# A hybrid decoder layer in three-pass fp32: conformer taps and line copies moved from DVE to ACT and POOL, prefix tokens loaded earlier, squares summed as a tree

## The chip, the cores and the metric

One Trainium2 chip, all eight cores, one program. The metric is the device time in microseconds of the slowest core. Every core works on 64 of the 512 prompt tokens with 384 tokens ahead of them (for the recurrent state and the convolutions), and on one of eight decode sequences of four tokens. Weights are read whole by each core.

## What is computed

One layer of a hybrid decoder. `h = rmsnorm(x)`; `proj = h @ w_in` is split into seven parts. Three mixers run beside each other and are merged with sigmoid gates:

```
ga = a1 * sigmoid(a2);  ca = dwconv31(ga);  y_a = silu(layernorm(ca)) @ conf_w_out
xbc = silu(dwconv4(xbc)); y_ssd = ssd(x, softplus(dt), B, C, state) + d*x
y_b = rmsnorm(y_ssd * silu(z)) @ ssm_w_out
y_c = (gelu(u) * chunk_spatial(layernorm(gelu(v)))) @ gmlp_w_out
x = x + (g0*y_a + g1*y_b + g2*y_c) @ w_o
ag, av = split(rmsnorm(x) @ ffn_w_up)
x = x + (silu(dwconv3(ag)) * av) @ ffn_w_down;   y = rmsnorm(x)
```

`dwconvN` is a causal depthwise convolution of N taps. All data are float32; the new states of the convolutions and of the recurrence are outputs too.

## The kernel before

**Units.** All weight matrices are cut into blocks of 128x512, in the order of use, and four blocks make a unit of 1 MB: 75 units. Units 0-1 are a2, 2-3 a1, 4-5 bc, 6-9 xs, 10-11 v, 12-13 u, 14-17 z, 18-29 the gates, 30-37 the three output projections, 38-41 w_o, 42-63 the eleven up tiles (two units each), 64-74 down. Each float32 product is done in three passes: a value is split into hi (its fp32r rounding) and lo (the rest), and PE sums hi x hi, hi x lo and lo x hi. So for every unit SP loads it (`unit`, L354), ACT makes hi (`split_hi`, one copy of 128x2048, L492), DVE makes lo in two halves (`split_lo`, L306, two subtractions of 128x1024), and PE does 4 x 3 matmuls of 512 columns (L876). The stationary side, activations by channel, is split the same way in small tensors (xs_main, xs_pre, br, hid).

**Slots.** Every engine runs its own hand-written order. `slots` goes through slots -2 to 75; in slot u an engine first splits weights up to unit ahead(u), then does the steps that its plan lists for slot u. PE does unit u and then its steps. ahead(u) is u + HI - 1, with HI = 5 places in the ring of hi parts (one less at four units whose weights are held for the prefix, and hand-set for slots up to 4). ACT waits for PE's use of unit u - HI before it writes hi of unit u. The raw and lo rings have seven places, from unit 26 on nine. All engines are in order: a step that waits holds up all that is behind it.

**Start (slots -2 to 5).** SP loads parameters, x_main (the core's own 128 tokens), unit 0, constants, units 1 to 3, w_dt, x_pre (390 prefix tokens, 1.56 MB), units 4 to 6, small tensors, and then the rest. x_main is scaled and split block by block. The squares of x_main and x_pre are summed over the eight channel blocks by one strided reduction each (L1172). PE sums them over channels with a product by ones (`sum_main`, `sum_prefix`, L923 to L930); ACT takes the root, DVE the reciprocal. `project_dt` (L936, L938) is a plain float32 product of w_dt with all tokens. After units 5, 7, 9 and 11 PE multiplies the held weights with the prefix (`held_product`, L902): 2, 4, 4 and 1 groups of 24 matmuls.

**Conformer convolution.** 31 taps over 100 columns for four channel blocks. Blocks 0 to 2 are on DVE, one instruction a tap (L1284), placed in slots by TAPS_DVE; block 3 on POOL, a product (L408) and an add (L410) a tap, placed by TAPS_POOL; slots 7 and 9 of DVE have five taps behind each short convolution besides. The last tap is done in two pieces. POOL's plan has besides: line_starts(2) in slot 9 (waits for the first four short convolutions), seg_rhs in slot 15 (L448, waits for all twelve short convolutions, whose lines lie in the same memory), mask_c and mask_ws in slot 16 (L455, L427). TAPS steps are appended behind the other steps of their slot. In slot 21 PE does state sums, the token mix and `turn_ca` (L1070), which waits for all four blocks; DVE's `stats_c` (slot 22, L1294) reads what it writes.

**ConvFFN.** For each up tile t that ends with unit e: ACT scales the rows (`up_rows`, slot e, L764), PE transposes them (slot e+1, L916), DVE copies the gate half into lines (L1498, L1499), does three taps for each of two channel blocks (L1504, L1506; slot e+2), ACT does silu (L770, slot e+3), DVE multiplies (L1520, L1521; slot e+3), ACT makes hi (L774) and DVE lo (L1527) of the hidden values (slot e+4), which the down product needs.

## Time and profile before

| | us |
|---|---|
| median of 3 runs (lowest, highest) | 382.2 (381.97, 384.73) |
| the profiled execution's own time | 382.67 |
| its span on the slowest core (core 4) | 380.8 |
| spans of the eight cores | 377.3 to 380.8 |

The span goes from the first to the last instruction of the slowest core; the rest of the time lies around it. Times below are us from the span's start on core 4. PE is TensorE (its matmuls' ends are modelled), PEld its weight loads, DVE VectorE, ACT ScalarE, POOL GpSimd, SP SyncE. "Idle before" is the time in which the engine had nothing to run ahead of an instruction, with what ended it.

### The profile page before, as it was taken

The numbers are of one execution on the slowest core, as the hardware profiler recorded it, in microseconds if no ns is written. First come the engines' busy times: TensorE is split into PE (matmuls) and PEld (weight loads), VectorE is DVE, ScalarE is ACT, GpSimd is POOL, SyncE is SP. The second block draws the span as 40 slices with busy tenths as digits, with TensorE's granted clock in tenths as the row PEclk, the third lists the DMA queues.
The fourth block names the chain that finished last, engine by engine and source line by source line (L and its number), as shares of the span: only waits on it lengthen the run. The fifth ranks groups of instructions, "written<-read, shape, count | busy, mean of one in ns | idle before, by whom it ended". The sixth has DMA issues, their size and how long they took to land.

```text
span 380.8 us, 4336 instructions; the slowest of 8 cores (377.3 to 380.8 us)
## 1 busy us (share of the span) xinstructions
PE 321.7 (84%) x1475; PEld 217.9 (57%) x1475; DVE 334.7 (88%) x570; ACT 230.1 (60%) x265; POOL 66.2 (17%) x90
## 2 busy tenths in 40 slices
PE   0598779989999993988989899599879998999892
PEld 0473678988998651555645455255545554555461
DVE  2767994998898999999999989996999999999963
ACT  4679725526437796565496439354667868676911
POOL 0000178816870006200001500000000000000010
PEclk9999869998999997899999989789989999999997
DMA  7998932405005499539997667879969999898001
GB/s 197 322 323 283 344 124 93 147 0 220 3 0 225 152 306 345 200 111 307 312 365 287 219 233 273 292 250 314 326 223 303 302 327 351 298 313 317 5 2 30
DMA packets 15717, 86.12 MB, mean 226 GB/s; under 512 B 2524, under 2 KB 4916, under 8 KB 6025
## 3 DMA queue, kind: packets, MB, share of 16 engines
q1 hardware_dynamic: 14200, 82.56, 64.5%
q10 hardware_dynamic: 1495, 3.28, 2.7%
q8 instruction: 12, 0.20, 0.2%
q14 instruction: 10, 0.08, 0.1%
HBM read 84.22 MB, written 1.61 MB: 225 GB/s over the span
## 4 chain that ended last, share of the span: by engine, by line
DVE 55%; PE 24%; issue 8%; ACT 6%; DMA 5%; SPq 1%; DVEq 0%; ACTq 0%
DVE w_lo L306 25%; PE ps L876 12%; PE ps L902 10%; DMA w_raw<-in_weights 5%; DVE more_lo L306 4%; ACT w_hi_part L492 4%; DVE cscr L1276 3%; DVE work L1506 3%; DVE ca L1284 2%; DVE work L1504 1%; DVE xs_pre L1185 1%; DVE tok L1333 1%; DVE cscr L1172 1%; ACT xc L555 1%; DVE rstd_b L1176 1%
## 5 line engine op out<-in xcount | busy, mean ns | idle before, releaser
L306 DVE TENSOR_TENSOR w_lo<-w_raw,w_hi_part 128x1024 fp32r<-128x1024 f32 x126 | 150.8, 1245 | 9.8 <-ACT w_hi_part L492 9.7
L492 ACT ACTIVATE w_hi_part<-w_raw 128x2048 fp32r<-128x2048 f32 x63 | 119.0, 1905 | 19.6 <-DMA w_raw<-in_weights 9.2
L876 PE MATMUL ps<-w_hi_part,xs_main 128*70 128x512 f32 (+1 forms) x240 | 81.7, 423 | 14.4 <-DVE w_lo L306 14.4
L876 PE MATMUL ps<-w_hi_part,br 128*70 128x512 f32 x272 | 89.9, 413 | 1.4 <-issue 1.1
L876 PEld LDWEIGHTS ps<-w_hi_part,xs_main 128*70 128x70 f32 (+1 forms) x240 | 39.7, 170 | 32.3 <-issue 16.0
L876 PEld LDWEIGHTS ps<-w_hi_part,br 128*70 128x70 f32 x272 | 38.2, 146 | 26.8 <-issue 6.7
L902 PE MATMUL ps<-xs_pre,w_hi_part 128*128 128x390 f32 x160 | 43.9, 357 | 5.5 <-DVE xs_pre L1185 4.1
L876 PE MATMUL ps<-w_lo,xs_main 128*70 128x512 f32 (+1 forms) x112 | 45.8, 409 | 0.0
L876 PE MATMUL ps<-w_lo,br 128*70 128x512 f32 x104 | 43.0, 414 | 0.0
L902 PEld LDWEIGHTS ps<-xs_pre,w_hi_part 128*128 128x128 f32 x160 | 31.0, 200 | 6.4 <-issue 4.4
L306 DVE TENSOR_TENSOR more_lo<-more_raw,w_hi_part 128x1024 fp32r<-128x1024 f32 x24 | 28.2, 1217 | 2.2 <-ACT w_hi_part L492 2.2
L876 PE MATMUL ps<-w_hi_part,hid 128*70 128x512 f32 x88 | 27.5, 394 | 1.2 <-ACT w_hi_part L492 1.2
L902 PE MATMUL ps<-xs_pre,w_lo 128*128 128x390 f32 x80 | 28.3, 353 | 0.0
L492 ACT ACTIVATE w_hi_part<-more_raw 128x2048 fp32r<-128x2048 f32 x12 | 22.6, 1903 | 5.3 <-PE ps L876 3.9
L1276 DVE SCALAR_TENSOR_TENSOR cscr<-work,params,cscr 128x521 f32<-128x521 f32 (+1 forms) x36 | 24.6, 687 | 0.9
L408 POOL TENSOR_SCALAR tap_product<-line_a,params 128x100 f32<-128x100 f32 (+2 forms) x31 | 24.5, 790 | 2.9
L471 POOL TENSOR_TENSOR cscr<-cscr,work 70x512 f32<-70x512 f32 x1 | 1.3, 1291 | 133.9 <-DVE stats L1390 133.9
L1284 DVE SCALAR_TENSOR_TENSOR ca<-line_a,params,ca 128x100 f32<-128x100 f32 (+1 forms) x93 | 24.5, 330 | 0.0
L876 PEld LDWEIGHTS ps<-w_lo,xs_main 128*70 128x70 f32 (+1 forms) x112 | 19.3, 172 | 8.4
L644 ACT ACTIVATE xc<-cscr 128x448 f32<-128x448 f32 x10 | 5.8, 577 | 25.9 <-DVE cscr L1276 25.9
L876 PEld LDWEIGHTS ps<-w_lo,br 128*70 128x70 f32 x104 | 15.4, 148 | 10.3 <-issue 1.5
L1010 PE MATMUL ps<-tok,b_tok 112*128 112x512 f32 x16 | 9.7, 737 | 9.8 <-DVE tok L1333 9.8
(225 smaller groups left out, 423.6 us busy)
## 6 DMA issues: line engine op xcount, KB each, us to landing
w_raw<-in_weights SPq DMA_DIRECT2D x63, 1024.0 KB, 7.5
more_raw<-in_weights SPq DMA_DIRECT2D x12, 1024.0 KB, 7.0
work<-in_x_pre SPq DMA_DIRECT2D x1, 1560.0 KB, 21.2
gates<-in_b_gate ACTq DMA_DIRECT2D x1, 840.0 KB
rows<-in_rows SPq DMA_DIRECT2D x1, 536.0 KB, 20.2
work<-in_x_main SPq DMA_DIRECT2D x1, 512.0 KB, 5.8
b_tok<-in_state_ssm ACTq DMA_DIRECT2D x1, 512.0 KB, 10.6
out_ssm_p<-h_pre ACTq DMA_DIRECT2D x1, 512.0 KB, 2.8
```

The source lines that it names most:

```text
L306: e.tensor_tensor(w_part(u, 1)[:, part], raw(u)[:, part], w_part(u, 0)[:, part].bitcast(F32), ALU.subtract).then_inc(w_lo_done, 1)
L408: n = mark(pool.tensor_scalar(tap_product[:, 0:src.shape[-1]], src, w, None, ALU.mult))
L492: act.activation(w_part(u, 0), raw(u), ACT.Copy).then_inc(w_hi, 1)
L555: act.activation(sq_pre, work[:, :, 0:PRE], ACT.Square).then_inc(sem("sq"), 1)
L644: act.activation(xc[:, b], cv[:, 0:START], ACT.Silu)
L876: mm = pe.matmul(acc[a][0:lhs.shape[-1]], lhs, w_part(u, wp)[:, j * BANK:(j + 1) * BANK], start=(k == 0 and n == 0), stop=(k == KBLOCKS[na ...
L902: mm = pe.matmul(pre[a][:, 0:PRE], w_part(v, wp)[:, c0:c0 + P], xs_pre[:, k, xp], start=(k == 0 and n == 0), stop=(k == KD - 1 and n == 2))
L1010: pe.matmul(st[g], b_tok[0:ST, t, g * STATE:(g + 1) * STATE], tok[0:ST, (0, 3)[q % 2]], start=(t == 0), stop=(t == STILES - 1)).then_inc(s ...
L1172: dve.tensor_reduce(dst, src.rearrange("p k n -> p n k"), SUM_X, ALU.add).then_inc(sem(done), 1)
L1276: dve.scalar_tensor_tensor(out=cv, in0=work[:, CONV_LINE[i], lo_ + t:n + t], scalar=param("ssm_w", b * SKW + t), in1=cv, op0=ALU.mult, op1 ...
L1284: return dve.scalar_tensor_tensor(out=dst, in0=src, scalar=w, in1=own, op0=ALU.mult, op1=ALU.add)
L1506: ins_ = dve.scalar_tensor_tensor(out=cv, in0=ln[:, r, k:k + n_f], scalar=w, in1=cv, op0=ALU.mult, op1=ALU.add)
```

## The change

- Two of the four conformer blocks go to POOL instead of one: DVE loses 31 taps, POOL gets 31. The tables say in which slots; what a slot lists beyond the taps that are left has no effect. POOL's product buffer becomes two in turn.
- In the ConvFFN the two line copies and the first tap of each block go from DVE to ACT (`lines_f`, slot e+2).
- w_dt and x_pre are loaded behind the constants, ahead of unit 1. x_main is scaled by DVE into a plain copy xs_f, split by one ACT copy and one DVE subtraction for all eight blocks. Squares are summed by three adds. The steps of the first slots are reordered on ACT, PE and DVE; w_dt is scaled by one instruction.
- The ring of hi parts has four places, so ahead(u) is u + 3.
- Plain float32 copies of the stationary tensors are kept (xs_f, br_f with 16 blocks, hid_f whole), two of them by extra ACT copies (`f32_of`, of gm and, twice, of the mixed rows). final_g moves to z_sb. Waits for scr between two halves go, as br_f has room for both.
- A table SPLIT_BLOCKS says how many blocks of a unit are split; the others would be multiplied unsplit from raw weights. It is 4 for all units, so every block is done in three passes as before.

The core of the diff (the block order, the waits of PE for renamed semaphores and the unused plain path are left out):

```diff
     END[_name] = _i // UB
-RAW, HI = 7, 5
+RAW, HI = 7, 4
...
 CONV_LINE = (0, 1, 2, 3, 4, 5, 6, 7, 0, 1, 2, 3)
-CONF_DVE, CONF_POOL = (0, 1, 2), (3,)
-TAPS_DVE = {6: 9, 8: 12, 10: 9, 14: 3, 16: 6, 19: 6, 20: 3 * CKW}
-TAPS_POOL = {6: 4, 7: 8, 8: 4, 9: 8, 10: CKW}
+CONF_DVE, CONF_POOL = (0, 1), (2, 3)
+TAPS_DVE = {6: 6, 8: 8, 10: 6, 14: 2, 16: 4, 19: 4, 20: 2 * CKW}
+TAPS_POOL = {6: 6, 7: 10, 8: 4, 9: 10, 10: 10, 16: 2 * CKW}
...
         w_hi_part = sb("w_hi_part", [P, HI, UB * BANK], F32R)
+        xs_f = sb("xs_f", [P, KD, P])
+        br_f = sb("br_f", [P, 16, R])
...
             load(consts[:, :], ins["consts"], "consts_landed")
+            load(w_dt[:, :, :], ins["w_dt"], "w_dt_landed")
+            load(work[:, :, 0:PRE], ins["x_pre"], "x_pre_landed")
...
             unit(3)
-            load(w_dt[:, :, :], ins["w_dt"], "w_dt_landed")
-            load(work[:, :, 0:PRE], ins["x_pre"], "x_pre_landed")
...
+            turn_of = [0]
...
                 pool.wait_ge(sem("pool_chain"), own_at)
-                n = mark(pool.tensor_scalar(tap_product[:, 0:src.shape[-1]], src, w, None, ALU.mult))
+                turn_of[0] += 1
+                product = tap_product[:, turn_of[0] % 2, 0:src.shape[-1]]
+                n = mark(pool.tensor_scalar(product, src, w, None, ALU.mult))
                 pool.wait_ge(sem("pool_chain"), n)
-                return pool.tensor_tensor(dst, tap_product[:, 0:src.shape[-1]], own, ALU.add)
+                return pool.tensor_tensor(dst, product, own, ALU.add)
...
+            def f32_of(src, at_, ready, count, done):
...
+                act.wait_ge(sem(ready), count)
+                act.activation(br_f[:, at_:at_ + 4], src, ACT.Copy).then_inc(sem(done), 1)
...
+            def hi_gm():
+                f32_of(by_block(pre[0], R), 0, "gm_turned", 1, "gm_f")
+                hi_of(by_block(pre[0], R), 0, "gm_turned", 1, "gm_hi")
...
+            def lines_f(t):
+                act.wait_ge(sem("f_turned"), t + 1)
+                if t == 0:
+                    act.wait_ge(sem("line_f_start"), 2)
+                src = by_block(tr[t % 2], R)
+                ln = line_f[:, UPB * t:UPB * (t + 1)]
+                act.activation(ln[:, :, FKW - 1:FKW - 1 + NP_], src[:, 0:UPB, 0:NP_], ACT.Copy).then_inc(sem("line_f"), 1)
+                act.activation(ln[:, :, LINE_F - TS:], src[:, 0:UPB, NP_:R], ACT.Copy).then_inc(sem("line_f"), 1)
+                act.wait_ge(sem("line_f"), 2 * (t + 1))
+                if t >= 2:
+                    act.wait_ge(sem("f_hid"), t - 1)
+                for r in range(UPB):
+                    act.activation(cv_f[:, t % 2, r], ln[:, r, 0:n_f], ACT.Copy,
+                                   scale=param("ffn_w", (UPB * t + r) * FKW)).then_inc(sem("f_first"), 1)
...
             plan = {
-                -2: [copy_table, x_main], -1: [squares_main], 1: [root_main, sigmoid_a], 2: [squares_prefix],
-                3: [lambda: x_prefix(0), root_prefix, lambda: x_prefix(1)], 5: [lines_a, raw_x(0)], 6: [dt_exp, store_a, store_line_a, lambda: store_x(0)],
+                -2: [copy_table, x_main], -1: [squares_main, root_main, squares_prefix],
+                1: [lambda: x_prefix(0), root_prefix, lambda: x_prefix(1), sigmoid_a], 5: [lines_a, raw_x(0)], 6: [dt_exp, store_a, store_line_a, lambda: store_x(0)],
...
                 early = t == len(up_end) - 1
+                plan.setdefault(e + 2 - early, []).append(lambda t=t: lines_f(t))
...
             plan = {
-                0: [sum_main], 3: [project_dt, sum_prefix], 4: [turn_ga], 5: [turn_dt], 6: [turn_x(0)], 7: [cumulate],
+                0: [sum_main, project_dt], 1: [sum_prefix], 4: [turn_ga], 5: [turn_dt], 6: [turn_x(0)], 7: [cumulate],
...
+            def gained_main():
+                dve.wait_ge(sem("params_landed"), 16)
+                dve.wait_ge(sem("x_main_landed"), 16)
+                for k in (0, 4):
+                    g = params[:, PARAM_AT["norm1_g"] + k:PARAM_AT["norm1_g"] + k + 4].unsqueeze(2).to_broadcast([P, 4, P])
+                    dve.tensor_tensor(xs_f[:, k:k + 4], work[:, k:k + 4, PRE:PRE + P], g, ALU.mult).then_inc(sem("x_gain"), 1)
...
             def x_lo_main():
-                for k in range(KD):
-                    dve.wait_ge(sem("x_hi"), k + 1)
-                    dve.scalar_tensor_tensor(out=xs_main[:, k, 1], in0=work[:, k, PRE:PRE + P], scalar=param("norm1_g", k),
-                                             in1=xs_main[:, k, 0].bitcast(F32), op0=ALU.mult, op1=ALU.subtract)\
-                        .then_inc(sem("x_lo"), 1)
+                dve.wait_ge(sem("x_gain"), 2)
+                dve.wait_ge(sem("x_hi"), 1)
+                dve.tensor_tensor(xs_main[:, :, 1], xs_f[:, :, :], xs_main[:, :, 0].bitcast(F32), ALU.subtract)\
+                    .then_inc(sem("x_lo"), 1)
...
                 dve.wait_ge(sem(ready), count)
-                dve.tensor_reduce(dst, src.rearrange("p k n -> p n k"), SUM_X, ALU.add).then_inc(sem(done), 1)
+                link(dve.tensor_tensor(src[:, 0:4], src[:, 0:4], src[:, 4:8], ALU.add))
+                link(dve.tensor_tensor(src[:, 0:2], src[:, 0:2], src[:, 2:4], ALU.add))
+                dve.tensor_tensor(dst, src[:, 0], src[:, 1], ALU.add).then_inc(sem(done), 1)
...
                 for k in range(4 * half, 4 * half + 4):
-                    dve.wait_ge(sem("x_hi"), KD + k + 1)
+                    dve.wait_ge(sem("x_hi"), 1 + k + 1)
...
                 dve.wait_ge(sem("w_dt_landed"), 16)
-                for k in range(KD):
-                    ins_ = dve.tensor_scalar(w_dt[:, k], w_dt[:, k], param("norm1_g", k), None, ALU.mult)
-                ins_.then_inc(sem("w_dt"), 1)
+                g = params[:, PARAM_AT["norm1_g"]:PARAM_AT["norm1_g"] + KD].unsqueeze(2).to_broadcast([P, KD, HEADS])
+                dve.tensor_tensor(w_dt[:, :, :], w_dt[:, :, :], g, ALU.mult).then_inc(sem("w_dt"), 1)
...
-                dve.wait_ge(sem("f_turned"), t + 1)
-                if t == 0:
-                    dve.wait_ge(sem("line_f_start"), 2)
-                if t >= 2:
-                    dve.wait_ge(sem("f_hid"), t - 1)
-                src = by_block(tr[t % 2], R)
+                dve.wait_ge(sem("f_first"), UPB * (t + 1))
                 ln = line_f[:, UPB * t:UPB * (t + 1)]
-                dve.tensor_copy(ln[:, :, FKW - 1:FKW - 1 + NP_], src[:, 0:UPB, 0:NP_])
-                link(dve.tensor_copy(ln[:, :, LINE_F - TS:], src[:, 0:UPB, NP_:R]))
-                for k in range(FKW):
+                for k in range(1, FKW):
                     for r in range(UPB):
-                        w, cv = param("ffn_w", (UPB * t + r) * FKW + k), cv_f[:, t % 2, r]
-                        if k == 0:
-                            ins_ = dve.tensor_scalar(cv, ln[:, r, 0:n_f], w, None, ALU.mult)
-                        else:
-                            ins_ = dve.scalar_tensor_tensor(out=cv, in0=ln[:, r, k:k + n_f], scalar=w, in1=cv,
-                                                            op0=ALU.mult, op1=ALU.add)
+                        cv = cv_f[:, t % 2, r]
+                        ins_ = dve.scalar_tensor_tensor(out=cv, in0=ln[:, r, k:k + n_f], scalar=param("ffn_w", (UPB * t + r) * FKW + k),
+                                                        in1=cv, op0=ALU.mult, op1=ALU.add)
...
             plan = {
-                -2: [x_lo_main], -1: [lambda: sum_blocks(sq_main, ssq[:, PRE:], "sq", 1, "ssq")],
-                1: [rstd_main], 2: [gain_dt, lambda: sum_blocks(sq_pre, ssq[:, 0:PRE], "sq", 2, "ssq")],
-                3: [glu, lambda: x_lo_prefix(0), rstd_prefix, dt_rows, lambda: x_lo_prefix(1)], 5: [lambda: [prefix_lines(pi) for pi in (0, 1)], dt_input], 6: [softplus],
+                -2: [gained_main, gain_dt], -1: [lambda: sum_blocks(sq_main, ssq[:, PRE:], "sq", 1, "ssq"), x_lo_main, rstd_main],
+                1: [lambda: sum_blocks(sq_pre, ssq[:, 0:PRE], "sq", 2, "ssq"), lambda: x_lo_prefix(0), rstd_prefix, dt_rows,
+                    lambda: x_lo_prefix(1)],
+                3: [glu], 5: [lambda: [prefix_lines(pi) for pi in (0, 1)], dt_input], 6: [softplus],
...
```

## Rows read from the trace of the kernel before

**Rows 1.** the page: busy us, share, instructions; then the chain's shares by engine
```profile
PE 321.7 (84%) x1475; PEld 217.9 (57%) x1475; DVE 334.7 (88%) x570; ACT 230.1 (60%) x265; POOL 66.2 (17%) x90
...
DVE 55%; PE 24%; issue 8%; ACT 6%; DMA 5%; SPq 1%; DVEq 0%; ACTq 0%
```

**Rows 2.** stretches: length, busy of PE, PEld, DVE, ACT, POOL, clock, DMA
```profile
280.00:340.00 60.00, 54.99 (x253) 32.47 (x252) 58.67 (x130) 45.87 (x52) 0.00 (x0) 0.97 0.91 306
340.00:374.00 34.00, 31.70 (x138) 18.38 (x136) 27.89 (x49) 19.27 (x20) 1.29 (x1) 1.00 0.32 112
```

**Rows 3.** waits of POOL: line, releaser, total us, times, longest
```profile
POOL work L448 <- DVE cscr L1276: 32.8, 1, 32.8
```

**Rows 4.** groups of DVE by shape: count, busy us, mean ns, idle before
```profile
L306 DVE TENSOR_TENSOR w_lo<-w_raw,w_hi_part 128x1024 fp32r<-128x1024 f32 x126 | 150.8, 1245 | 9.8 <-ACT w_hi_part L492 9.7
...
L1172 DVE TENSOR_REDUCE cscr<-xc 128x390 f32<-128x3120 f32 x1 | 5.6, 5626 | 2.9 <-ACT xc L555 2.9
...
L1504 DVE TENSOR_SCALAR work<-work,params 128x72 f32<-128x72 f32 x22 | 4.7, 255 | 0.4
...
L1498 DVE COPY work<-ps 128x132 f32<-128x132 f32 x11 | 3.2, 287 | 0.0
...
L1499 DVE COPY work<-ps 128x8 f32<-128x8 f32 x11 | 1.7, 154 | 0.0
```

**Rows 5.** groups of ACT by shape
```profile
L770 ACT ACTIVATE work<-work,params 128x72 f32<-128x72 f32 x22 | 6.6, 348 | 15.9 <-DVE work L1506 15.9
...
L646 ACT ACTIVATE xs<-cscr 128x4 f32<-128x4 f32 x12 | 2.3, 189 | 0.0
```

**Rows 6.** timeline of PE, start: start us, us, what, idle before
```profile
13.70 1.19 PE L876 MATMUL ps<-w_hi_part,xs_main 128*128 128x512 f32 x2 [13.70 <-DVE w_lo L306]
...
28.17 5.41 PE L936 MATMUL ps<-work,w_dt 128*16 128x390 f32 x16
...
49.75 0.99 PE L902 MATMUL ps<-xs_pre,w_hi_part 128*128 128x390 f32 x2 [4.05 <-DVE xs_pre L1185]
```

**Rows 7.** timeline of POOL, taps and masks
```profile
57.22 0.55 POOL L408 TENSOR_SCALAR tap_product<-line_a,params 128x100 f32<-128x100 f32 x1
...
58.35 0.54 POOL L408 TENSOR_SCALAR tap_product<-line_a,params 128x100 f32<-128x100 f32 x1
...
64.53 1.19 POOL L410 TENSOR_TENSOR ca<-tap_product,ca 128x100 f32<-128x100 f32 x1
65.82 2.44 POOL L408 TENSOR_SCALAR tap_product<-line_a,params 128x100 f32<-128x100 f32 x1
68.34 1.06 POOL L410 TENSOR_TENSOR ca<-tap_product,ca 128x100 f32<-128x100 f32 x1
...
146.24 2.97 POOL L448 TENSOR_TENSOR work<-small,consts 70x1120 f32<-70x1120 f32 x1 [32.85 <-DVE cscr L1276]
...
150.54 4.51 POOL L427 TENSOR_TENSOR wst<-wst,consts 128x280 f32<-128x280 f32 x2
```

**Rows 8.** timeline of DVE, in several stretches
```profile
64.24 4.91 DVE L306 TENSOR_TENSOR w_lo<-w_raw,w_hi_part 128x1024 fp32r<-128x1024 f32 x4 [1.44 <-ACT w_hi_part L492]
...
79.94 1.25 DVE L1284 SCALAR_TENSOR_TENSOR ca<-line_a,params,ca 128x100 f32<-128x100 f32 x5
...
104.17 1.64 DVE L1284 SCALAR_TENSOR_TENSOR ca<-line_a,params,ca 128x100 f32<-128x100 f32 x5
...
203.75 4.62 DVE L306 TENSOR_TENSOR w_lo<-w_raw,w_hi_part 128x1024 fp32r<-128x1024 f32 x4
...
308.64 2.36 DVE L306 TENSOR_TENSOR w_lo<-w_raw,w_hi_part 128x1024 fp32r<-128x1024 f32 x2
...
315.49 2.36 DVE L306 TENSOR_TENSOR w_lo<-w_raw,w_hi_part 128x1024 fp32r<-128x1024 f32 x2
```

**Rows 9.** timeline of PE, the transposition of ca
```profile
180.62 0.60 PE L1070 MATMUL ps<-consts,ca 128*70 128x128 f32 x4
```

**Rows 10.** the chain of waits, its last long piece
```profile
356.99 16.83 PE ps L876 x72
```

More of the change, by code:

```diff
@@ L131, with parts @@
 PLAIN = [u for u in range(UNITS) if u not in ENDING and u + 1 not in HELD]
+SPLIT_BLOCKS = [4] * UNITS
+assert len(SPLIT_BLOCKS) == UNITS
+SPLIT_UNITS = [u for u in range(UNITS) if SPLIT_BLOCKS[u]]
+def parts(u):
+    s = SPLIT_BLOCKS[u]
+    return {0: [], 1: [(3, 4)], 2: [(2, 4)], 3: [(1, 3), (3, 4)], 4: [(0, 2), (2, 4)]}[s]
+HI_COUNT = [sum(1 for v in SPLIT_UNITS if v <= u) for u in range(UNITS)]
+HI_SLOT = [(HI_COUNT[u] - 1) % HI for u in range(UNITS)]
+HI_LAST = [SPLIT_UNITS[HI_COUNT[u] - 1 - HI] if SPLIT_BLOCKS[u] and HI_COUNT[u] > HI else None for u in range(UNITS)]
+LO_BEFORE = [sum(len(parts(v)) for v in range(u)) for u in range(UNITS)]
 STARTING = {-2: -1, -1: 0, 0: 1, 1: 3, 2: 3, 3: 5, 4: 7}
@@ L740, in hi_scaled @@
             def hi_scaled(h, ready, at_, done):
-                hi_of(by_block(scr, R), at_, ready, h + 1, done)
+                hi_of(br_f[:, at_:at_ + 4], at_, ready, h + 1, done)
             def hi_y():
```

151 lines of the change are left out of this document (83 added, 68 removed).

## Prediction

> **What bounds the kernel now.** I read the busy shares first [rows 1]: DVE is busy 88% of the span and PE 84%, POOL 17%, ACT 60%. PE's share is modelled, so I asked stage by stage. From 280 to 340 DVE is busy 58.67 of 60 us [rows 2], and the chain of waits puts 55% on DVE against 24% on PE [rows 1]. From some 120 us to 357 us DVE is the engine that sets the pace, half of it with the low parts of the weights: 126 instructions of 1.25 us and 24 more [rows 4]; only the last 72 matmuls, 16.83 us from 356.99, are PE's own [rows 10]. So what leaves DVE between 120 and 357 us is gained, unless it comes back as a wait. POOL looks free: its waits show 32.8 us in which it stands before its mask product, for the end of the last short convolution on DVE [rows 3]. The change gives POOL 31 taps more, so the question is where in time its idle stretches lie.
>
> **The path to the transposition of the conformer rows.** This is where POOL's result is needed. PE transposes ca70 (L1070) in slot 21, at 180.62 [rows 9], and it is in order: nothing behind it runs until all four channel blocks are done. Before, POOL's one block was ready some 67 us ahead of that.
>
> Now POOL has two blocks: 62 taps, each a product and an add. 6+10+4+10+10 = 40 of them are placed in slots 6 to 10, 22 in slot 16, behind seg_rhs (slot 15), mask_c and mask_ws. A clean tap pair costs 1.13 us (57.22 to 58.35 [rows 7]). The first 40 fit: they begin at about 53 and 90 us (20 and 20), at 1.1 to 1.5 us each, and end near 120. Then POOL stands idle as before, because seg_rhs overwrites memory of the convolution lines and waits for all 36 conv instructions. It began at 146.24 and mask_ws ended at 150.54 + 4.51 = 155.05 [rows 7]. What does the change do to that start? Two things:
> - The start of the kernel. The first product of PE, at 13.70 [rows 6], now waits for one low part of all eight blocks, which DVE makes behind the sum of squares: about 17.2, so +3.5. DVE then waits for the root, which needs PE's first unit (4.9 us) and its sum: DVE idles some 6 us. The projection of dt (5.41 us [rows 6] and 1.9) moves before unit 1, where PE had time. The squares' sum falls from 5.63 [rows 4] to an estimated 3.2: three adds of 1560, 780 and 390 elements, at the 1.15 us per 1024 at which L306 instructions follow each other, with 0.1 to 0.2 each for the link. But it moves ahead of units 4 and 5, and its sum blocks PE before unit 2. Walking the orders through, the prefix's low parts are done at 46 instead of 49.6, while unit 5 follows at 54.7: the held products begin at about 54.7, not 49.75 [rows 6]. There PE came from 4.05 us of idling and took 0.99 us for two matmuls [rows 6], 0.52 some 6 us later; now it comes to them busy, so 48 matmuls take 8.6 us and not 11.5. At the third prefix line, DVE's step at 77.2, I get 78.2: +1.0. Bounds: -4 (if unit 0's late start is absorbed) to +5.
> - Ten DVE taps fewer by slot 10 (2.4 us). They lie partly where PE is the bound, and POOL, now busy all through, slows DVE: five taps took 1.25 us with POOL idle and 1.64 with POOL at work [rows 8]. I count these against each other.
> So seg_rhs starts at about 147.3 and the masks end at 156.3 (152 to 160).
>
> From there 22 taps, with four last pieces for two blocks, are 24 pairs, of which the short ones are cheaper: 23.3 x 1.13 = 26.3 us clean. Even clean they end at 182.6. PE would be there by 177: DVE has no conformer taps left after slot 14, so 5 us of DVE work are gone from slots 16, 19 and 20. But clean they are not. While DVE makes low parts of weights, POOL nearly stands: from 64.53 to 69.40 it finished three instructions (1.19, 2.44, 1.06 us [rows 7]), which clean take 0.40, 0.53 and 0.40 and with their gaps 1.7 us, while DVE did four L306 in 4.91 us instead of 4.62 [rows 8]. That is a pace of 0.34. The second mask_ws product shows it as well: the pair took 4.51 [rows 7], one of the two nearly all of it. From 156.3 DVE runs seven units of low parts (16.3 us) and 3.6 us of other tensor operations from SBUF, in some 28 us; then it too stops, because stats_c needs the transposed rows. By that time, 184, POOL has done 19.5 x 0.34 + 8.2 = 14.8 of its 26.3. The remaining 11.5 run clean: the transposition comes at **195.5**, not at 180.6.
>
> The Trainium skill (SBUF — State Buffer, section "Who interferes with whom") says that a DVE instruction with two SBUF inputs contends with a GpSimd instruction that reads SBUF, and that the loser fully blocks. The trace agrees in direction, but three POOL instructions did get through four back-to-back subtractions. By the rule's letter the pace inside those 19.5 us would be 0 instead of 0.34 (the third rival).
>
> **From the transposition to the ConvFFN.** Before, the step own_rows and the third gate ended at 203.75 [rows 8], 23.1 behind it. Now the hi ring has four places, so steps come one low part (2.3 us) sooner in DVE's order, but DVE is left with ready weights only up to unit 25. PE's next units release ACT's hi 26, 27, 28 one by one, 2.9 us each, and 5 us for the first if PE's clock has dropped over the 18 us of waiting, as it had after the 4 us before 49.75. I count 20.6 with full clock and 23.1 with half, and take 21.5: 217.0, which is +13.3. From there to unit 46 DVE is the bound as before; same instructions, +0.
>
> The plain f32 copies (three of 128x280, 0.4 each) lie on ACT, whose results DVE takes up behind a low part: 0, at most 1.2. x_gain, w_dt in one piece, the loads' order: in the start above. final_g in z_sb: read 100 us later, 0. Double tap product: the waits around it stay, 0. All blocks go in three passes as before, so PE's work and ACT's and DVE's splits are unchanged; the plain path isn't used.
>
> **The ConvFFN.** Per up tile (two units) DVE had 6.85 us (308.64 to 315.49 [rows 8]), without idle time. Off it go two copies (0.287 + 0.154) and two first taps; as pitches, 0.40 + 0.46 = 0.86 us, which leaves 6.0. PE needs 24 matmuls of 0.234 (16.83/72 [rows 10]) and a turn: 5.95. ACT gets two copies and two scaled copies, 0.19 to 0.35 each by its nearest rows [rows 5], 1.0 together, on top of 45.87/60 x 6.85 = 5.2 [rows 2]: 6.2 at most, 6.07 by pitches. So the three nearly meet, and a tile takes 6.1 to 6.3: over nine tiles, to unit 64, I take **-5.0** (bounds -2 if ACT's waits for the copies come in line, -6.5). In the down products, units 64 to 74 from 340.2 to 373.8, PE is busy 31.70 of 34 us [rows 2], its waits being for DVE. Now PE is the bound in all eleven units and not in the last six: 33.6 us before, 11 x 2.81 (12 matmuls) + 0.4 now: **-2.3** (bounds 0 and -3). The last 7 us stay.
>
> **Sum.** 380.8 + 13.3 - 5.0 - 2.3 = 386.8 us span; the profiled execution took 382.67, so 1.9 outside it: 388.7. It lies 0.5 above the median of the runs shown (382.2). With that taken off, 388.2.
>
> **Rivals.**
> 1. POOL keeps pace. If POOL's taps in slot 16 run clean, the transposition comes at 182.6, where PE is not half clocked behind: + 20.6 gives 203.2, nothing lost, and the ConvFFN's 7.3 us stay: 375 (faster). For it: clean pairs of 1.13 at 57 and 70 us. Against: the 0.34 beside low parts, which fill over half of this stretch. It decides below a transposition at 186. Chance 0.16.
> 2. Between: pace 0.7 beside low parts, or masks done at 152; transposition at 186 to 192, 378.4 to 386. The loss and the gain cancel. Chance 0.24.
> 3. POOL blocked wholly beside DVE work that reads two tensors from SBUF: by 184 only 8.2 done, 18.1 left, transposition at 202, then 23: 225, +21.3 - 7.3, median 395.7. Against it are the three instructions that got through [rows 7]. Chance 0.12. It is also what the Trainium skill's page named above would have.
> 4. The new order of the start gains 4 us rather than losing 1, its held products beginning near 50. PE then still waits for POOL, whose masks come 4 to 5 us sooner: about 384. That is inside the second.
> The forecast itself has 0.48.
>
> **How the numbers follow.** 1% is 3.8 us, about what a measurement of this kernel can tell from no change. Slower than 386 are the forecast (nearly all of it) and rival 3: 0.58. Within 1%: rival 2 and the forecast's edge, 0.25. Faster: rival 1, 0.17. The range leaves out half of rival 1 and the top of rival 3: 377 to 395. The forecast's own is 384 to 393.
>
> **What would show it.** In the changed profile: a wait of PE (the transposition of ca) for POOL's tap line of over 10 us near 180 to 195, and one of DVE's stats_c behind it; POOL's taps at 2 us and more per pair between 156 and 184 and 1.13 behind it; the transposition at 195 +- 4; masks ending at 156 +- 3; an up tile of 6.1 to 6.3 us; DVE's groups short of 31 taps, 22 first taps and 22 copies. It is wrong if the transposition comes before 186, if the masks end before 150, or if the up tile stays at 6.85.

## The result, and the profile after

| | before | after |
|---|---|---|
| median, us | 382.2 | 403.0 |
| ratio (95% interval) | | 1.0522 (1.0472 to 1.0572) |
| span, slowest core | 380.8 (core 4) | 401.0 (core 6) |
| the same program again, with the experiments | 382.2 | 397.7, ratio 1.0399 (1.0379 to 1.0418) |

The change makes the kernel slower by 4 to 5%. The prediction said 388.2 us and 377 to 395: the sign was right, the size wrong. Where cores of a run stood at a lower clock than the rest, as four cores of one die did in every kernel of one later comparison, the one before too, only the spans of the other cores are used (called undisturbed), and a time in brackets has the slower cores in it. The first view to read is that of the cores, because the eight are not alike:

```profile
core 4: 395.3 us, clock 0.942
core 5: 393.6 us, clock 0.950
core 6: 401.0 us, clock 0.888
core 7: 399.0 us, clock 0.887
```

Cores 0, 1, 4 and 5 end at 393.6 to 395.7 us, cores 2, 3, 6 and 7 at 399.0 to 401.0. In the windows view (length, busy us of PE, PEld, DVE, ACT, POOL, granted clock, DMA) core 4 and then core 6 show where:

```profile
60.00:100.00 40.00, 39.25 (x215) 36.17 (x215) 31.11 (x73) 18.98 (x34) 26.05 (x43) 0.96 0.38 110
100.00:140.00 40.00, 39.66 (x204) 33.67 (x202) 35.70 (x68) 24.52 (x35) 18.74 (x34) 1.00 0.34 108
...
180.00:200.00 20.00, 4.67 (x25) 3.21 (x25) 6.63 (x11) 2.31 (x3) 17.30 (x29) 0.64 0.64 213
```

```profile
60.00:100.00 40.00, 40.00 (x205) 38.13 (x204) 27.65 (x71) 16.63 (x27) 23.31 (x43) 0.80 0.25 82
100.00:140.00 40.00, 40.00 (x181) 36.32 (x180) 32.15 (x63) 18.12 (x36) 20.48 (x36) 0.79 0.22 82
140.00:180.00 40.00, 36.73 (x143) 22.13 (x142) 39.35 (x50) 32.00 (x37) 22.44 (x22) 0.81 0.81 265
```

Core 6's PE runs at 0.8 of its clock from 60 to 180 us, is never idle between 60 and 140, and yet gets 181 matmuls done between 100 and 140 where core 4 gets 204. That is 5.7 us of the 20.2 by which the span grew; core 4, which does not have it, grew by 14.5. The prediction's steps are therefore judged on core 4, the core of its rows.

Its landmarks, as starts in us (before; forecast; after): PE's first product 13.7; 17.2; 18.3. Held products 49.8; 54.7; 57.1. Third prefix line 77.2; 78.2; 81.2. Masks done 155.1; 156.3; 156.1. Transposition of ca 180.6; 195.5; 198.8. Third gate 203.1; 216.4; 223.0. Residual of the first mixed half 244.5; no forecast of its own; 264.3. Last residual 373.8; no forecast; 388.4.

The wait that was forecast is there, on PE and behind it on DVE. These are the rows of the two timelines and POOL's end; they answer to [rows 9] and [rows 7]:

```profile
198.77 1.04 PE L1141 MATMUL ps<-consts,ca 128*70 128x128 f32 x4 [15.33 <-issue]
```

```profile
199.85 0.69 DVE L1372 TENSOR_REDUCE stats<-ps 70x1 f32<-70x512 f32 x1 [13.37 <-PE ps L1141]
```

```profile
150.15 2.98 POOL L468 TENSOR_TENSOR work<-small,consts 70x1120 f32<-70x1120 f32 x1 [29.98 <-DVE cscr L1354]
...
154.45 1.61 POOL L447 TENSOR_TENSOR wst<-wst,consts 128x280 f32<-128x280 f32 x2
156.05 0.63 POOL L428 TENSOR_SCALAR tap_product<-line_a,params 128x100 f32<-128x100 f32 x1
...
163.35 2.56 POOL L428 TENSOR_SCALAR tap_product<-line_a,params 128x100 f32<-128x100 f32 x1
...
179.54 6.16 POOL L430 TENSOR_TENSOR ca<-tap_product,ca 128x100 f32<-128x100 f32 x1
185.69 0.53 POOL L428 TENSOR_SCALAR tap_product<-line_a,params 128x100 f32<-128x100 f32 x1
186.30 0.40 POOL L430 TENSOR_TENSOR ca<-tap_product,ca 128x100 f32<-128x100 f32 x1
...
198.47 0.20 POOL L430 TENSOR_TENSOR ca<-tap_product,ca 128x4 f32<-128x4 f32 x1
```

The trace names "issue" as what ended PE's idle time, but POOL's last tap ends at 198.67 and the transposition starts 0.1 us later. PE was there at 183.4. POOL still stands idle for 30 us before seg_rhs and then needs 42.6 us for 24 pairs. Set one of its rows beside DVE's in the same time: the add that started at 179.54, 0.6 us ahead of the first of these rows, takes 6.16 us instead of 0.40.

```profile
180.18 2.34 DVE L322 TENSOR_TENSOR w_lo<-w_raw,w_hi_part 128x1024 fp32r<-128x1024 f32 x2
182.45 0.73 DVE L1502 SCALAR_TENSOR_TENSOR gates<-ps,stats,gates 70x512 f32<-70x512 f32 x1
183.11 2.34 DVE L322 TENSOR_TENSOR w_lo<-w_raw,w_hi_part 128x1024 fp32r<-128x1024 f32 x2
```

It ends 0.2 us after these three. The step between the two pairs of subtractions reads PSUM (0.73 us), and even so the add did not get through there. From 185.7 on, where DVE has one more step from PSUM (to 186.5) and then stands idle, pairs follow each other at 0.98 us.

### The profile page after: what moved, and what is told of

It is laid out like the page before. It is cut to its first block, busy times and chain, and to the rows that moved or that the text cites. A ratio compares the mean times of both kernels' runs of the same rounds, so it can differ in the third digit from the quotient of the medians.

```text
span 401.0 us, 4342 instructions; the slowest of 8 cores (393.6 to 401.0 us)
## 1 busy us (share of the span) xinstructions
PE 334.8 (83%) x1475; PEld 229.1 (57%) x1475; DVE 317.5 (79%) x486; ACT 235.9 (59%) x304; POOL 106.1 (26%) x153
## 3 DMA queue, kind: packets, MB, share of 16 engines
HBM read 84.22 MB, written 1.61 MB: 214 GB/s over the span
## 4 chain that ended last, share of the span: by engine, by line
PE 39%; DVE 34%; ACT 14%; issue 9%; DMA 2%; SPq 0%; ACTq 0%; DVEq 0%
PE ps L947 20%; DVE w_lo L322 18%; PE ps L973 12%; ACT w_hi_part L515 8%; DVE more_lo L322 4%; DMA w_raw<-in_weights 2%; PE ps L969 2%; ACT tok L792 1%; PE ps L1081 1%; PE ps L987 1%; ACT work L806 1%; DVE cscr L1354 1%; DVE tok L1411 1%; DVE gates L1533 1%; ACT xc L573 1%
## 5 line engine op out<-in xcount | busy, mean ns | idle before, releaser
L322 DVE TENSOR_TENSOR w_lo<-w_raw,w_hi_part 128x1024 fp32r<-128x1024 f32 x126 | 151.2, 1249 | 12.5 <-ACT w_hi_part L515 12.4
L947 PE MATMUL ps<-w_hi_part,xs_main 128*70 128x512 f32 (+1 forms) x240 | 87.5, 450 | 20.1 <-DVE xs_main L1243 18.0
L947 PEld LDWEIGHTS ps<-w_hi_part,xs_main 128*70 128x70 f32 (+1 forms) x240 | 43.3, 186 | 39.2 <-DVE xs_main L1243 18.0
L428 POOL TENSOR_SCALAR tap_product<-line_a,params 128x100 f32<-128x100 f32 (+2 forms) x62 | 49.7, 802 | 0.2
L947 PE MATMUL ps<-w_lo,xs_main 128*70 128x512 f32 (+1 forms) x112 | 49.3, 440 | 0.0
L973 PE MATMUL ps<-xs_pre,w_hi_part 128*128 128x390 f32 x160 | 45.6, 371 | 0.0
L491 POOL TENSOR_TENSOR cscr<-cscr,z_sb 70x512 f32<-70x512 f32 x1 | 3.3, 3338 | 128.0 <-DVE stats L1468 128.0
L430 POOL TENSOR_TENSOR ca<-tap_product,ca 128x100 f32<-128x100 f32 (+2 forms) x62 | 34.7, 559 | 5.2
L973 PEld LDWEIGHTS ps<-xs_pre,w_hi_part 128*128 128x128 f32 x160 | 33.5, 218 | 0.3
L947 PEld LDWEIGHTS ps<-w_lo,xs_main 128*70 128x70 f32 (+1 forms) x112 | 21.0, 188 | 9.1 <-issue 0.4
L947 PEld LDWEIGHTS ps<-w_lo,br 128*70 128x70 f32 x104 | 15.1, 145 | 10.3 <-issue 1.3
L1343 DVE TENSOR_TENSOR work<-ps,rstd_b 128x390 f32<-128x390 f32 x10 | 5.6, 563 | 15.6 <-PE ps L973 15.6
```

Of the source, the lines that this page charges most:

```text
L322: e.tensor_tensor(w_part(u, 1)[:, cols], raw(u)[:, cols], w_part(u, 0)[:, cols].bitcast(F32), ALU.subtract).then_inc(w_lo_done, 1)
L428: n = mark(pool.tensor_scalar(product, src, w, None, ALU.mult))
L430: return pool.tensor_tensor(dst, product, own, ALU.add)
L947: mm = pe.matmul(acc[a][0:lhs.shape[-1]], lhs, w_part(u, wp)[:, j * BANK:(j + 1) * BANK], start=(k == 0 and n == 0), stop=(last and n == 2))
L973: mm = pe.matmul(pre[a][:, 0:PRE], w_part(v, wp)[:, c0:c0 + P], xs_pre[:, k, xp], start=(k == 0 and n == 0), stop=(k == KD - 1 and n == 2))
L1343: dve.tensor_tensor(work[:, CONV_LINE[i], SKW - 1:SKW - 1 + PRE], pre[a][:, 0:PRE], rstd_b[:, 0:PRE], ALU.mult)\
```

## The experiments

All ratios are against the kernel before, timed beside it on the same chip; spans and landmarks are of core 4 unless said otherwise. Line numbers in rows are those of the kernel that is named.

**1. Which part costs what: the taps.** In the changed kernel the taps are first placed elsewhere and then given back to DVE; a third kernel makes their move alone.

```diff
-TAPS_POOL = {6: 6, 7: 10, 8: 4, 9: 10, 10: 10, 16: 2 * CKW}
+TAPS_POOL = {6: 6, 7: 10, 8: 4, 9: 10, 10: 2 * CKW}
```

> The changed kernel, but POOL's last 22 taps stand in slot 10 instead of slot 16, so ahead of seg_rhs and the masks. Same computation. Theory (the taps' place: POOL idles 34.9 us before seg_rhs and then takes 42.6 us for 24 pairs that PE's transposition waits for): at the 1.55 us a pair that it had between 93 and 121 us, POOL has its taps done near 157, seg_rhs starts some 7 us later (157), the masks end near 163 and PE, which needs seg_rhs at 161 and the masks in slot 21, comes to the transposition unhindered, near 183 to 186 instead of 198.8. Everything behind it moves by 13 to 15 us: 403.0 - 14 = 389 us. Rival (the ring of four hi places and the start carry the loss): the transposition comes sooner but DVE and ACT then meet the same waits for hi parts, and the time stays above 397. Rival (PE's clock near 0.81 from 60 to 200 us in half of the cores carries it): above 397 too, with the stretch unchanged.

Measured 387.4 us, ratio 1.0129 (1.0087 to 1.0171). The transposition came at 184.9 to 192.0 over the eight cores, not 183 to 186: the taps lasted until seg_rhs began, at 162.4 to 166.6 and not at 157, and the masks ended at 171 to 173. On every core PE waited for seg_rhs, 2.0 to 7.8 us. So placing the taps first removes two thirds of the loss (10.3 us of the 15.9 between 397.7 and the next kernel's 381.8) and makes another, smaller wait: POOL's 62 pairs don't fit beside DVE's work in either place.

```diff
-CONF_DVE, CONF_POOL = (0, 1), (2, 3)
+CONF_DVE, CONF_POOL = (0, 1, 2), (3,)
+(the tables of taps of the kernel before)
```

> The changed kernel with the split of the conformer taps as before: three channel blocks on DVE, one on POOL, with the tables of before. Same computation. Theory (POOL's taps are the loss): no wait of PE for POOL at the transposition, which comes at 180.6 plus the start's 4.0 = 184.6; third gate at 203.75 + 4 = 207.8 instead of 223.0, ConvFFN and tail as in the changed kernel: 403.0 - 15.2 = 387.8 us. If the start's 4 us are absorbed by the time DVE sets the pace, 384. Rival (DVE's own work was the bound there, so moving taps was right and the loss lies in the start and the ring): 31 taps of 0.25 us return to DVE and the time stays at 400 or rises.

Measured 381.8 us, 0.9984 (0.9974 to 0.9994): better than the forecast by 6 us, since 403.0 had the low clock in it, which this run had not. Transposition at 183.8, third gate at 206.2.

> The kernel before with one part of the change alone: two of the four conformer blocks on POOL, the new tables of taps, and the product buffer in two (with one buffer the two interleaved blocks would overwrite it). Same computation. Theory: masks end at 152 to 155, POOL then needs some 43 us for its 24 pairs, the transposition comes at 195 to 198 instead of 180.6, the third gate at 217 to 222; nothing is given back in the ConvFFN: 382.2 + 14 to 18 = 396 to 400 us. Rival (the loss needs the late start or the ring of four): within 3 us of before, 379 to 386.

Measured 399.1 us, 1.0427 (1.0398 to 1.0455), transposition at 194.5. POOL's 24 pairs took 151.7 to 194.4 = 42.7 us, to 0.1 the time they take in the changed kernel. This kernel has the old start and the ring of five, so neither is needed for the loss:

```profile
194.49 1.04 PE L1074 MATMUL ps<-consts,ca 128*70 128x128 f32 x4 [15.34 <-issue]
```

Its third gate follows 24.4 us behind, as in the changed kernel (24.2), with five hi places instead of four: the ring is not what stretches that part either.

**2. The ConvFFN alone.** Before, with `lines_f` on ACT.

> The kernel before with one part of the change alone: in the ConvFFN the two line copies and the first tap of each block are on ACT. Same computation. Theory: an up tile takes 6.1 to 6.3 us instead of 6.85, nine tiles give 5.0, the down products 0 to 2.3: 382.2 - 5 to - 7 = 375 to 377 us. Rival (ACT is late with the copies, or PE's bound lies at DVE's): within 2 us of before.

Measured 377.0 us, 0.9855 (0.9837 to 0.9873): -5.4 us, the mechanism as forecast. From its DVE timeline a tile is (316.62 - 304.06)/2 = 6.28 us, where it was 6.85 [rows 8]:

```profile
304.06 2.36 DVE L306 TENSOR_TENSOR w_lo<-w_raw,w_hi_part 128x1024 fp32r<-128x1024 f32 x2 [0.21 <-ACT w_hi_part L492]
...
316.62 2.36 DVE L306 TENSOR_TENSOR w_lo<-w_raw,w_hi_part 128x1024 fp32r<-128x1024 f32 x2 [0.21 <-ACT w_hi_part L492]
```

DVE now waits 0.21 us a tile for ACT's hi part: ACT carries the copies and is just behind.

**3. Start or ring.** 381.8 (experiment 1) less 377.0 leaves 4.9 us.

> The kernel before with the ConvFFN lines on ACT (377.0 us) and the ring of hi parts at four places instead of five. Same question from the other side: if the start's order is what costs, 377 to 378.5; if the ring of four is, 381 to 382.

376.6 us, 0.9851 (0.9833 to 0.9868): four places cost nothing.

> The changed kernel with one conformer block on POOL (as in the run before) and besides the ring of hi parts back at five places. To make room the plain copy of x lies in memory of h_pre, the plain copies of the others have 12 blocks, and the three extra ACT copies are gone. That run took 381.8 and before with only the ConvFFN lines on ACT took 377.0: 4.85 us are left for the start's order and the ring. If the start has them (PE's held products begin at 57 instead of 49.6 and the third prefix line at 80.4 instead of 77.0), this stays at 380.5 to 382. If the ring has them, it comes to 377 to 378.

382.4 us, 1.0004 (0.9992 to 1.0015): the start has them all. Then the order of its steps (ACT, PE, DVE, slots -2 to 3) and its loads was put back, keeping the split of x in one piece and the tree:

```diff
--1: [squares_main, root_main, squares_prefix], 1: [x_prefix(0), ...
+-1: [squares_main], 1: [root_main, sigmoid_a], 2: [squares_prefix], 3: [x_prefix(0), ...
-0: [sum_main, project_dt], 1: [sum_prefix]
+0: [sum_main], 3: [project_dt, sum_prefix]
```

> The kernel with one block on POOL and five places (382.4), in which the steps of slots -2 to 3 on ACT, PE and DVE and the order of the loads are put back as they stood in the kernel before; what is left of the new start is the x split in one piece and the tree. Theory (the order is what costs 5.4 us): held products at 50 to 51, seg_rhs at 146, 376.5 to 378. Rival (the one-piece split, which delays PE's first product by 3 to 4 us, is what costs): 380 to 382.

> The kernel with one block on POOL, five places, and the steps and loads of the start in the order of before, once more: its first time was taken where four cores ran at a lower clock, so it could not be set against the 382.4 us of the same kernel with the new order. The other four cores ended at 370 to 373 us. Forecast 374 to 376 us: the order of the start costs 6.5 to 8.5 us, and the split of x in one piece neither gains nor loses against the kernel with the tree alone (374.9).

The first time, the undisturbed cores ended at 370.1 to 373.1 us, below the forecast, with the held products 3 us sooner than it had them; the second gives 374.6 us, 0.9798 (0.9781 to 0.9814). The new order costs 382.4 - 374.6 = 7.8 us. DVE's timelines say how. In the kernel with the new order:

```profile
24.11 0.16 DVE L1253 RECIPROCAL stats<-stats 128x1 f32<-128x1 f32 x1 [6.92 <-ACT stats L583]
...
28.86 6.91 DVE L322 TENSOR_TENSOR w_lo<-w_raw,w_hi_part 128x1024 fp32r<-128x1024 f32 x6 [3.54 <-ACT w_hi_part L515]
```

and with the old:

```profile
16.97 2.36 DVE L322 TENSOR_TENSOR w_lo<-w_raw,w_hi_part 128x1024 fp32r<-128x1024 f32 x2 [0.74 <-ACT w_hi_part L515]
...
30.34 1.78 DVE L1247 TENSOR_TENSOR xc<-xc 128x1560 f32<-128x1560 f32 x1 [3.78 <-ACT xc L573]
```

DVE stood 10.5 us before it could make the low part of unit 1, and began it at 28.9 instead of 17.0. PE's held products began at 56.3 and at 46.9. From the third prefix line on DVE has little slack, so most of that delay reached the end. Which half of the order does it?

> The kernel with one block on POOL, five places, and the steps of the first slots as before (its undisturbed cores ended at 370 to 373), with the loads of w_dt and x_pre ahead of unit 1 again. If the loads' order is what costs (units 1 to 3 land 7 us later and DVE and PE wait for them), held products begin at 52 or later and the time is 378 to 382. If the steps' order is, 374 to 376.

> The other half: the new order of the steps (root, projection of dt and prefix sums ahead of unit 1) with the loads in the order of before, so w_dt and x_pre land behind units 1 to 3. If the steps' order alone costs, 380 to 384: steps that stand ahead of unit 1 wait for x_pre, which lands some 7 us later. If it needs the loads' order, 374 to 377.

386.9 us, 1.0109 (1.0087 to 1.0130), and 392.1 to 396.3 us, 1.0292 (1.0246 to 1.0338); neither was forecast so high. In the first, the held products began at 52.2 to 53.8, as forecast, and the cores at full clock ended at 374.3 to 378.9 over its four runs, 4 to 6 us behind those of the old order (369.2 to 372.8); the others, at 0.81 for long stretches as core 6 of the changed kernel, at 383 to 385.5 in the profiled run. So the loads' order alone costs 4 to 6 us, and the rest of that median is the clock. The steps' order alone is worse than both together (six cores at full clock end at 386 to 389, the other two at 392 and 394): DVE's w_dt step stands ahead of its first low part and waits for w_dt, and PE's first product came at 26.9:

```profile
26.93 1.22 PE L945 MATMUL ps<-w_hi_part,xs_main 128*128 128x512 f32 x2 [26.93 <-DVE xs_main L1241]
```

**4. The tree.** Added to the kernel of experiment 2 at its old place, with w_dt scaled in one instruction.

> The kernel before with the ConvFFN lines on ACT (377.0), the squares summed as a tree and w_dt scaled in one instruction, each at its old place. Theory (the tree itself is a gain of 2.3 us on DVE, 3.32 instead of 5.63, and what costs in the changed start is the order): DVE's prefix low parts come 2 to 3 us sooner, PE's held products begin at 47 to 48 instead of 49.6, and 1 to 3 us are left at the end: 374 to 376. Rival (the time there is PE's or the transfers'): 376.5 to 377.5.

> The kernel before with the ConvFFN lines on ACT, the squares summed as a tree and w_dt scaled in one instruction, once more: its first time was taken where four of the cores ran at a lower clock (for the kernel before too). The other four ended at 370 to 371, against 372 to 375 without tree. Forecast 373 to 374.5 us, which is 2.0 to 2.4% under before.

The undisturbed cores of the first ended at 369.7 to 371.0. The second gives 374.9 us, 0.9806 (0.9790 to 0.9821), 0.4 above its forecast and 2.0 us under 377.0; held products from 46.6 on. The tree is a gain; with the one-piece split on top (374.6, above) nothing more is seen. These two are the best kernels found, 2% under before.

**5. Moving only what fits.** 20 taps of one block on POOL, all before seg_rhs.

> The kernel before with the ConvFFN lines on ACT (377.0) and 20 taps of block 2 (the 11th to the last) on POOL behind its own block, all ahead of seg_rhs, with the product buffer in two. At 1.57 us a pair (the pace of the run with all taps before the masks, from 93 us on) POOL ends near 149, so seg_rhs starts 3 us later than at 146, which PE needs only near 158. DVE loses 20 taps of 0.25 us in slots 14 to 20, 5 us. If DVE's time sets the transposition, it comes at 176 to 178 instead of 180.5 and the kernel takes 373 to 375; if POOL's traffic slows DVE by as much, or the masks come late, 377 or more.

A miss. The undisturbed cores ended at 374.2 to 376.1, against 372.4 to 375.2 of experiment 2's kernel without it, and 369.7 to 371.0 of the tree's beside it. seg_rhs began at 151.2 to 152.5, not 149, and the transposition came at 179.6 to 182.1, not 176 to 178. Not because PE waited for POOL: on these four cores it never did. Part of what DVE saved was lost ahead of that: beside POOL's masks five of its taps took 2.92 us, where five without POOL took 1.25 [rows 8]. And PE had no slack left: from 170 to 180 it was busy 9.8 to 10.0 of 10 us, against 8.4 in experiment 2's kernel. Which of the two weighs more is open.

**6. What holds POOL.** In the changed kernel the low parts of units 18 to 25, which DVE makes while POOL does its last 24 pairs, were made in three other ways; each leaves the rounding error of these weights out or replaces it.

```diff
+                if 18 <= u <= 25:
+                    e.tensor_copy(w_part(u, 1)[:, cols], raw(u)[:, cols]).then_inc(w_lo_done, 1)
+                    continue
```

> The changed kernel, in which the low parts of units 18 to 25, made while POOL does its last 22 taps, are copied from the raw weights (one input from SBUF) instead of subtracted (two inputs), the same 128x1024 elements; the rounding error of these weights is so left out and the product is another. Theory: it is DVE's two-input instructions that hold POOL back. Then POOL's 24 pairs run near the 0.99 us that they take while DVE stands still, 24 us in all instead of 42.6, and the transposition comes at 180 to 184 instead of 198.8: 403 - 15 = 388. Rival (any full DVE instruction holds POOL back, or the pair is slow of itself in that stretch): the copies are as slow for POOL, the transposition stays at 195 or later, above 398.

> The changed kernel, in which the low parts of units 18 to 25 are again a copy (here of the hi part, so the rounding error of these weights is replaced by another number) with one input from SBUF, but read with a stride of 2. The contiguous copies took 0.73 us each for 1024 elements, faster than one element a cycle (1.2 us for the subtraction), and POOL's tap instructions beside two of them still grew to 1.96 us. Theory A (an engine's second way into SBUF is what DVE takes from POOL, for a second input or for the doubled speed): the strided copy takes 1.1 to 1.3 us a piece, as long as a subtraction, but leaves POOL alone; its 24 pairs take 23 to 26 us, and the transposition comes at 180 to 184. Theory B (any DVE instruction over a full tile blocks POOL): POOL's pairs are as slow as in the changed kernel, 42 us, transposition at 197 to 199.

> The changed kernel, in which the low parts of units 18 to 25 are made by a DVE reduction over one element each (one input from SBUF, a plain copy of the hi part in effect, so the rounding error of these weights is replaced by another number). Both copies tried before ran at 0.73 to 0.76 us for 1024 elements, twice the pace of the subtraction, and both held POOL's taps back; so neither told whether it is the second way into SBUF or any DVE work. If the reduction goes one element at a time it takes 1.1 to 1.3 us a piece. Theory A (DVE's second way into SBUF is what POOL loses): POOL's 24 pairs then take 23 to 26 us, the transposition comes at 179 to 184 and the time is near 385. Theory B (any DVE work over a full tile): POOL takes 38 us or more, transposition at 194 to 199.

| low parts of 18 to 25 | one DVE piece | POOL's 24 pairs | transposition | us |
|---|---|---|---|---|
| subtraction (changed kernel, again; core 4) | 1.25 | 155.6 to 198.2 = 42.6 | 198.3 | 397.7 |
| copy (core 4) | 0.73 | 155.6 to 188.6 = 33.0 | 188.7 | 388.5 |
| strided copy (core 0) | 0.76 | 156.4 to 189.7 = 33.3 | 189.8 | (395.2) |
| reduction over one element (core 3) | 1.21 | 155.4 to 179.8 = 24.4 | 181.9 | (386.7) |

The copies did not tell the theories apart, since they ran at nearly twice the pace of the subtraction. The first one met its 388 us by luck: POOL took 33.0 us and not 24, and against 397.7 it gained 9.1, not 15. The strided one missed its forecast of 1.1 to 1.3 us a piece; and it does not read in steps of 2, as the forecast has it: as written it reads elements 0, 512, 1, 513 and so on, a jump of about 512. The reduction did tell them apart. It moved the undisturbed cores from the changed kernel's 393.7 to 395.2 us to 375.1 to 377.1. In the groups of DVE, and in POOL's timeline in the middle of them:

```profile
L324 DVE TENSOR_REDUCE w_lo<-w_hi_part 128x1024 fp32r<-128x1024 f32 x16 | 18.5, 1206 | 0.0
```

```profile
163.61 0.54 POOL L433 TENSOR_SCALAR tap_product<-line_a,params 128x100 f32<-128x100 f32 x1
164.23 0.40 POOL L435 TENSOR_TENSOR ca<-tap_product,ca 128x100 f32<-128x100 f32 x1
164.61 0.54 POOL L433 TENSOR_SCALAR tap_product<-line_a,params 128x100 f32<-128x100 f32 x1
165.23 0.40 POOL L435 TENSOR_TENSOR ca<-tap_product,ca 128x100 f32<-128x100 f32 x1
```

DVE is as busy as with the subtractions (18.5 us against 19.2), reads one tensor from SBUF instead of two, and POOL does not notice it: beside the reductions every pair takes 0.99 us. In the same run the pairs beside DVE's steps with two inputs from SBUF (0.7 to 1.0 us each) still take 1.3 to 1.6 us:

```profile
169.59 0.97 POOL L433 TENSOR_SCALAR tap_product<-line_a,params 128x100 f32<-128x100 f32 x1
170.64 0.53 POOL L435 TENSOR_TENSOR ca<-tap_product,ca 128x100 f32<-128x100 f32 x1
```

With copies, one input at the doubled pace, POOL loses 33.0 - 24.4 = 8.6 us of the 10.9 that the 16 pieces fill; with two inputs 42.6 - 24.4 = 18.2 of 19.2. The Trainium skill (SBUF — State Buffer, section "Who interferes with whom") states all three: a DVE instruction with two SBUF inputs contends with a GpSimd read, a copy in a two-port mode does, a reduction never does, and the loser fully blocks. The measured 18.2 of 19.2 us is that rule nearly to the letter; for the copies 8.6 of 10.9 agrees in kind, less closely.

**7. The clock.**

> The changed kernel itself, unaltered. Its cores 2, 3, 6 and 7 showed a granted clock of 0.81 over most of 60 to 200 us and ended 5 to 6 us behind the others, while the same start with the taps elsewhere (the two kernels derived from it) showed no such stretch. If the stretch belongs to this program, it is there again in a pair or two of cores and the time is 403; if it belonged to those executions, all cores end near 394 to 396 and the time is 397 to 398.

397.7 us, with all eight cores at 393.7 to 395.2 and clocks of 0.938 to 0.950. So the stretch at 0.81 is not a property of the program alone. It came back in parts of the cores of the reduction kernel (cores 0, 1, 4, 5 at 382.6 to 386.6 against 375.1 to 377.1) and of the kernel with the loads moved. In its windows, below, core 4:

```profile
80.00:100.00 20.00, 20.00 (x103) 18.74 (x103) 18.07 (x42) 9.24 (x21) 9.07 (x12) 0.76 0.28 107
100.00:120.00 20.00, 20.00 (x100) 19.74 (x99) 15.18 (x38) 7.51 (x15) 13.29 (x25) 0.81 0.00 0
```

and on core 0, which kept its clock:

```profile
80.00:100.00 20.00, 20.00 (x120) 18.86 (x120) 18.70 (x47) 12.48 (x25) 9.57 (x14) 1.00 0.31 107
100.00:120.00 20.00, 20.00 (x111) 18.96 (x111) 18.19 (x42) 7.41 (x17) 13.98 (x22) 1.00 0.20 60
```

The affected cores come in pairs (0 and 1, 2 and 3, and so on). PE is busy without a break where it happens, but so it is on core 0, which kept its clock. The Trainium skill (TensorE: Matmul & The Clock Gate, section "Seeing it yourself") names a peak-current limiter that takes a whole die to 13/16 = 0.81 of the clock. The level agrees with the 0.81 here; that two cores of a die keep 1.00 beside two at 0.81 does not. What makes one execution fall into it and another not was not found.

## Why the prediction was wrong, step by step

The time lies above the range, and not for the clock alone: at full clock the same program took 397.7 us, still 2.7 above it. With the runs the change splits into terms. At full clock it costs 397.7 - 382.2 = +15.5 us: the taps +15.9 (397.7 against 381.8), the start's order +7.8, the tree -2.0, the ring 0, the ConvFFN -5.4. These add to +16.3; they were taken from pairs of kernels and so add up only to within a microsecond. The clock adds 5.3 (403.0 - 397.7).

- **PE waits for POOL's taps behind the masks.** Right: it is the main term, and experiments 1 and 6 show it from both sides.
- **POOL's pace.** The step that failed most in its reasoning. 0.34 was read from three instructions beside four subtractions [rows 7], of which the last ended only with the subtractions; so few give no pace. A whole stretch gives (19.2 - 18.2)/19.2 = 0.05. It was also applied to seven units of low parts, and there were eight. The error was smaller than it could have been, because a clean pair took 0.98 to 0.99 us, not 1.13: most likely as, with two product buffers and two blocks in turn, a product need not wait for the add ahead of it. All 24 took 24.4 us undisturbed, against 26.3 in the prediction. Together: 42.6 us against 39.2, which is the 3.3 us by which the transposition missed. Rival 3, full blocking, was the right mechanism with 1.13 as its wrong size (it gave 202); its own terms, +21.3 - 7.3 on 382.2, add to 396.2 and not 395.7.
- **"What leaves DVE is gained", and PE ready by 177.** PE stood ready at 183.4, so rival 1's 375 was out of reach too. Taking taps off DVE gained little even with POOL nearly free: the undisturbed cores of the reduction kernel end at 375.1 to 377.1 us, the cores of the kernel with all three blocks back on DVE at 377.4 to 379.6. That is some 2 us for 31 taps of 0.25 (7.8 us).
- **The start, "+1.0", bounds -4 to +5.** Mis-sized: +4.0 at the third prefix line on core 4. The walk through the orders had DVE's wait for the root (6 us forecast, 6.67 here) but not the 3.54 behind it for hi of unit 1, which ACT can only make after the root and the squares of the prefix that now stand ahead of it. Against the tree's own gain the order costs 7.8.
- **The masks at 156.3.** 156.1, but by two errors that cancel, which is luck: seg_rhs came 2.9 us later than forecast, and mask_ws, taken at its old 4.51 [rows 7], took 1.61. That is no chance of one core: on all eight the masks end 5.9 us after seg_rhs begins, before 8.8.
- **From the transposition to the end of the third gate, 21.5.** Mis-sized: 24.9 (223.68 - 198.77), by two parts. Without a wait the way takes 23.1 in the kernel before, and no less in the reduction kernel with its four hi places (to the gate's start 22.5 in both): the 2.5 us for steps that come sooner in DVE's order were not there. The other 1.8 us are PE's lower clock after its wait (0.64 over 180 to 200 in the windows above). Before and after, the next step behind PE's unit starts at:

```profile
186.60 1.03 PE L1051 MATMUL ps<-consts,xs 128*70 128x128 f32 x8
```

```profile
206.55 1.04 PE L1122 MATMUL ps<-consts,xs 128*70 128x128 f32 x8
```

  From the transposition to here PE has no wait and the same work, and takes 5.98 us before and 7.78 after; from here to the gate it is 16.5 in both. With five hi places (experiment 1's third kernel) the whole is as long. The prediction had 20.6 at full clock and took 0.9 for the clock: 2.5 + 1.8 - 0.9 is the 3.4 that it missed.
- **ConvFFN -5.0, down products -2.3.** The steady tile was right (6.27 against 6.1 to 6.3), and so were the down products. The number of tiles was wrong. First turn of the up rows, fourth turn and first down product, before and then after:

```profile
279.59 0.47 PE L916 MATMUL ps<-consts,tok 70*128 70x70 f32 x4 [2.56 <-ACT tok L764]
...
296.43 0.41 PE L916 MATMUL ps<-consts,tok 70*128 70x70 f32 x4
...
340.21 0.62 PE L876 MATMUL ps<-w_hi_part,hid 128*70 128x512 f32 x2
```

```profile
299.68 0.47 PE L987 MATMUL ps<-consts,tok 70*128 70x70 f32 x4 [1.21 <-ACT tok L792]
...
316.36 0.47 PE L987 MATMUL ps<-consts,tok 70*128 70x70 f32 x4 [0.44 <-ACT tok L792]
...
357.08 0.62 PE L947 MATMUL ps<-w_hi_part,hid 128*70 128x512 f32 x2
```

  The first three tiles take 16.8 us before and 16.7 after: they were not yet at DVE's steady 6.85. So the way to the first down product is 3.2 us shorter (60.6 and 57.4), not 5.0. From there to the last residual it is 33.6 and 31.3: the -2.3 of the forecast. With +0.3 ahead of the first turn, the way from the first mixed residual to the last is 5.2 us shorter ((388.4 - 264.3) - (373.8 - 244.5)); the part alone gave -5.4.
- **Not in the prediction at all:** the stretch at 0.81 of the clock, 5.3 us of the 403.0. No row of before shows it.

On core 4 the errors are +3.3 at the transposition, +3.4 behind it and +2.1 in the ConvFFN, less 0.3 in between: 395.3 against 386.8.

## What to carry to other kernels

Before work is moved to GpSimd, ask what VectorE does in that very stretch: beside VectorE's subtractions with two SBUF inputs GpSimd lost 18.2 of 19.2 us, so its free time is where VectorE waits, reduces or is busy from PSUM for long (0.73 us between two subtractions gave no opening), and idle time in the profile that stands before a dependency can't be used behind it. A pace should be read from a stretch as long as the one it is applied to, not from three instructions. And a change of four parts wants its parts measured one by one: here two of them (first taps and line copies on ScalarE, the tree) give 2%, and the other two take it back three times over.
